# An expert with 97 to 128 tokens as one last block of four units in a mixture-of-experts kernel

### What does this kernel compute?

```python
def _moe(h, router_g, router_e, w1, w3, w2):
    ...
    e_val, e_idx = lax.top_k(jax.nn.softmax(e_logits, axis=-1), TOP_K)
    gate = g_val * e_val / jnp.sum(e_val, axis=-1, keepdims=True)
    expert = g_idx * E_PER_GROUP + e_idx
    ...
    def block(args):
        tok, e = args
        xb = h[tok]
        return (jax.nn.silu(xb @ w1[e]) * (xb @ w3[e])) @ w2[e]
    ...
    y = jnp.zeros((T, D_MODEL), jnp.float32).at[slot_tok].add(
        out.reshape(-1, D_MODEL).astype(jnp.float32) * slot_w[:, None])
```

### Which lines change?

An expert with 97 to 128 tokens is no longer cut. It is worked last, as one block of four units (`WIDE` = 128), number 31. Its first three units come by the usual gather; the fourth by a transfer of its own ahead of POOL's loop (`xg_end`), and DVE turns it ahead of the last `x_flip`. Its up has four units (L2700, 128 products). Its down is eight products of 128 rows by 512 columns, tokens in rows, into banks 0 and 1 (L2709). Its output is not scattered: ACT and DVE each move a 128 x 512 half into `eo_last`, from which the second norm adds it as it did the part's.

So there are 31 blocks of three units and one of four, instead of 32 of three and one of one. The last weights belong to block 31, in set 1. PE's main loop is one turn shorter; blocks 28 and 29 stand behind it in straight code, then the second loop (one turn) does up(30) and down(29), then come down(30), the up of block 31 and its down:

```diff
-                with e.Fori(E1, last) as b:
+                for n in range((E2 - 2) // NSET * NSET + 1, E2):
+                    up(n, n % NSET, n // NSET + 1)
+                    down(n - 1, (n - 1) % NSET, (n - 1) // NSET + 1)
+                with e.Fori(E2, last) as b:
                     up(b, UP_SET, b)
                     down(e.snap(b - 1), DOWN_SET, b)
+                down(e.snap(last - 1), UP_SET, E2 // NSET + 1)
                 e.wait_ge(S["e_xT"], last + 1)
                 e.wait_ge(S["e_hm"], last)
                 for q in range(4):
+                    e.wait_ge(W["w13" + "abcd"[q] + str(END_SET)], 16 * (E1 // NSET + 1))
                     for k in range(2):
...
+                        for r in range(NR + 1):
+                            for j in range(4):
+                                mm = e.matmul(bank[UPB + r][j * CG:(j + 1) * CG, 0:2 * P], xgT[:, 2 * q + k, r * CG:(r + 1) * CG], w13[END_SET][q][:, k, j, :],
+                                              start=(q == 0 and k == 0), stop=(q == 3 and k == 1))
                     mm.then_inc(S["e_up"], 1)
-                down(e.snap(last - 1), UP_SET, E1 // NSET + 1)
                 e.wait_ge(S["e_hT"], last + 1)
...
+                        for d in range(2):
+                            mm = e.matmul(bank[UPB + d][:, :], hT[:, c, :], w2[END_SET][h][:, k, d * 512:(d + 1) * 512], start=(c == 0), stop=(c == 3))
```

SP asks for the weights in the order w2 of block 30, w1/w3 of block 31, w2 of block 31. On ACT and DVE:

```diff
-                with e.Fori(1, last + 1) as b:
+                with e.Fori(1, last) as b:
                     tanh(b)
                     evict(e.snap(b - 1))
+                evict(e.value_load(ends[0:1, 0:1], min_val=E1 - 1, max_val=REST - 2))
+                tanh(last, units=NR + 1)
...
+                e.activation(eo_last[:, 0:512], bank[UPB][:, :], ACT.Copy, scale=tok_last[:, 1:2])
...
+                e.wait_ge(S["e_x_end"], 16)
+                e.transpose(xgT[:, :, BLK:WIDE], xg_end.rearrange("p (k b) -> p k b", b=CG))
                 x_flip(last)
                 gate(before)
                 mark(two_before)
                 h_flip(before)
-                gate(last)
                 mark(before)
-                h_flip(last)
+                gate(last, units=NR + 1)
+                h_flip(last, units=NR + 1)
```

In the routing, the slot of a token follows from its expert's own column, so the tables need fewer forms. Of the 42 small DVE instructions between the one-hot products and `listed` (L2470 to L2513) 16 are left (L2489 to L2505). Six of the removed ones (`far13` to `free2`) now stand earlier in DVE's queue, beside about seven new ones; one of the new ones is 128 x 288:

```diff
+                step(e.scalar_tensor_tensor(el, before_t, float(BLK), bc1(shift, P, NTT, E), ALU.is_ge, ALU.mult))
+                e.tensor_tensor(before_t, before_t, el, ALU.add).then_inc(S["r_before"], 1)
...
+                step(e.tensor_tensor(dest, dest, first_at, ALU.add))
...
+                for t in (source, order):
+                    e.scalar_tensor_tensor(t[0:1, 0:E1], iota[0:1, 0:E1], end_of[0:1, 0:1], iota[0:1, 0:E1], ALU.is_ge, ALU.add)
```

More of the change, by code:

```diff
@@ L2282, in program @@
         before_t = A(P, NTT, E)
-        row = [A(P, E) for _ in range(10)]
+        row = [A(P, E) for _ in range(8)]
         NX = NBMAX - E1
         cmp_ = Arena(one_hots_at)(1, NX, E)
-        oexp, oseq, is_extra, is_main, is_part, behind = [A(1, NX) for _ in range(6)]
-        part_of = A(P, 1)
-        one = [A(1, 1) for _ in range(6)]
-        span_, moved, pick_main = [A(1, E) for _ in range(3)]
-        listed = A(P, 2, NBMAX + 2)
+        oexp, oseq, is_end = [A(1, NX) for _ in range(3)]
+        wide_of = A(P, 1)
+        swapped, end_of = [A(1, 1) for _ in range(2)]
+        first_at = A(P, 2, NTT)
         dest = A(P, 2, NTT)
@@ L2429, in _ @@
-                step(e.tensor_tensor(count, upto_t[:, :, NTT - 1], star, ALU.add))
+                count, until, xblk = upto_t[:, :, NTT - 1], row[6], row[7]
+                step(e.scalar_tensor_tensor(over, count, float(BLK), number, ALU.is_gt, ALU.mult))
+                step(e.scalar_tensor_tensor(over, count, float(WIDE), over, ALU.is_le, ALU.mult))
+                step(e.tensor_reduce(wide_of, over, AX, ALU.max))
+                step(e.tensor_scalar(star, number, wide_of[:, 0:1], None, ALU.is_equal))
@@ L2502, in _ @@
-                e.tensor_scalar(order[0:1, NBMAX:NBMAX + 4], iota[0:1, 0:4], 0.0, float(NBMAX), ALU.mult, ALU.add)
-                for k in range(2):
-                    e.tensor_scalar(ends[0:1, k:k + 1], total, float(E - 1 - k), None, ALU.add)
-                step(e.tensor_scalar(table[0:1, 0:1], total, float(E), None, ALU.add))
-                later = iota[0:1, 0:NOVER]
-                far13, near13, far2, near2 = [A(1, NOVER) for _ in range(4)]
-                e.tensor_scalar(far13, later, 12.0, float(4 * E1 - 11), ALU.mult, ALU.add)
@@ L2509, in _ @@
[L2509 to L2513 removed]
+                turn, total = iota[0:1, 0:NX], row[6][0:1, E - 1:E]
+                step(e.tensor_scalar(swapped, wide_of[0:1, 0:1], 1.0, None, ALU.min))
@@ new lines, in _ @@
+                e.tensor_scalar(table[0:1, 0:1], total, float(E1), None, ALU.add)
+                for k in range(2):
+                    e.tensor_scalar(ends[0:1, k:k + 1], total, float(E1 - 1 - k), None, ALU.add)
+                e.tensor_scalar(order[0:1, NBMAX:NBMAX + 4], iota[0:1, 0:4], 0.0, float(NBMAX), ALU.mult, ALU.add)
+                done[0] += 1
+                step(e.scalar_tensor_tensor(oseq, turn, total, iota[0:1, E:E + NX], ALU.is_lt, ALU.mult))
+                e.scalar_tensor_tensor(order[0:1, E1:NBMAX], is_end, end_of[0:1, 0:1], oseq, ALU.mult, ALU.add)
@@ L2713, in _, with tanh @@
                 last = last_block(e)
-                def tanh(n, first=False):
+                def tanh(n, first=False, units=NR):
                     e.wait_ge(S["e_up"], 4 * n + 4)
@@ L2759, in x_flip, with gate @@
                         e.wait_ge(S["e_up"], 4 * n)
-                    e.transpose(xgT.rearrange("p k (r b) -> p k r b", b=CG), xg.rearrange("p r (k b) -> p k r b", b=CG)).then_inc(S["e_xT"], 1)
-                def gate(n, first=False):
+                    e.transpose(xgT[:, :, 0:BLK].rearrange("p k (r b) -> p k r b", b=CG), xg.rearrange("p r (k b) -> p k r b", b=CG)).then_inc(S["e_xT"], 1)
+                def gate(n, first=False, units=NR):
                     e.wait_ge(S["e_th"], n + 1)
@@ L2788, in _ @@
                 h_flip(0, first=True)
-                before, two_before = [e.value_load(ends[0:1, k:k + 1], min_val=E - 1 - k, max_val=NBMAX - 2 - k) for k in range(2)]
+                before, two_before = [e.value_load(ends[0:1, k:k + 1], min_val=E1 - 1 - k, max_val=REST - 2 - k) for k in range(2)]
                 with e.Fori(1, before) as b:
```

209 lines of the change are left out of this document (95 added, 114 removed).

### Where does the old version spend its time?

How to read it: one execution, slowest core, us unless ns; L and a number is a source line. 1 busy time by engine, 2 the same in 40 slices (tenths; PEclk the granted TensorE clock), 3 DMA queues, 4 the chain that set the end, 5 groups by cost and what they waited for, 6 DMA issues and landing times. The chain is left out here.

```text
span 1472.1 us, 33644 instructions
## 1 busy us (share of the span) xinstructions
PE 1368.9 (93%) x13661; PEld 960.7 (65%) x13661; DVE 671.2 (46%) x1362; ACT 309.4 (21%) x843; POOL 566.1 (38%) x452
## 2 busy tenths in 40 slices
PE   8999999998998999999999858999999989999864
PEld 4678888865566668887777534666666766666641
DVE  4757787842325567666667471112112111111127
ACT  1311011113113444443443100011001001100015
POOL 4212423402223235543334012445545544445435
PEclk9999999999998999999999979999999999999987
DMA  6334333244136232213321199999999999999936
GB/s 250 89 97 99 76 78 102 61 121 160 47 110 245 90 100 80 86 66 115 115 94 44 72 396 376 388 399 399 396 396 404 395 395 398 395 395 395 392 87 237
DMA packets 129606, 318.04 MB, mean 216 GB/s; under 512 B 48120, under 2 KB 86512, under 8 KB 103672
## 3 DMA queue, kind: packets, MB, share of 16 engines
q1 hardware_dynamic: 109720, 294.35, 53.3%
q0 software_dynamic: 18656, 18.15, 5.7%
q10 hardware_dynamic: 1152, 4.52, 0.8%
HBM read 277.05 MB, written 47.74 MB: 221 GB/s over the span
## 5 line engine op out<-in xcount | busy, mean ns | idle before, releaser
L2660 PE MATMUL bank<-sb_arena 128*32 128x256 f32 x6144 | 341.5, 381 | 12.2 <-DVE sb_arena L2768 5.7
L2660 PEld LDWEIGHTS bank<-sb_arena 128*32 128x32 f32 x6144 | 222.9, 111 | 125.4 <-issue 13.2
L515 PE MATMUL bank<-sb_arena 128*128 128x276 f32 x1008 | 235.0, 395 | 0.0
L2631 POOL DMA_INDIRECT d_acc<-sb_arena,sb_oidx x96 | 152.1, 1584 | 194.0 <-ACT sb_arena L2726 166.0
L515 PEld LDWEIGHTS bank<-sb_arena 128*128 128x128 f32 x1008 | 191.0, 190 | 44.0
L2676 PE MATMUL bank<-sb_arena 128*32 128x256 f32 x3072 | 172.9, 379 | 7.7 <-ACT sb_arena L2726 7.6
L2676 PEld LDWEIGHTS bank<-sb_arena 128*32 128x32 f32 x3072 | 110.6, 110 | 66.4 <-ACT sb_arena L2726 9.9
L2624 POOL DMA_INDIRECT sb_arena<-d_x,sb_idx x99 | 102.6, 1037 | 109.4 <-DVE sb_idx L2754 51.8
L2773 DVE TENSOR_SCALAR sb_oidx<-sb_slot 128x3 int32 x32 | 5.6, 174 | 286.1 <-DMA d_acc<-sb_arena,sb_oidx 285.7
L2726 ACT ACTIVATE sb_arena<-bank,sb_arena 128x256 f32<-128x256 f32 x96 | 38.5, 472 | 397.1 <-DVE sb_arena L2774 387.7
L1281 PE MATMUL bank<-sb_arena 128*128 128x512 f32 (+1 forms) x256 | 119.7, 596 | 0.0
(11 more groups left out here) (420 smaller groups left out, 1842.5 us busy)
## 6 DMA issues: line engine op xcount, KB each, us to landing
sb_arena<-w SPq DMA_DIRECT2D x192, 1024.0 KB, 28.1
sb_arena<-w_conv SPq DMA_DIRECT2D x28, 512.0 KB, 4.8
sb_arena<-d_conv SPq DMA_DIRECT2D x7, 1792.0 KB, 7.3
d_conv<-sb_arena SPq DMA_DIRECT2D x22, 512.0 KB, 3.3
sb_arena<-d_gam SPq DMA_DIRECT2D x8, 768.0 KB, 5.2
d_x<-sb_arena SPq DMA_DIRECT2D x9, 512.0 KB, 2.6
sb_arena<-xT ACTq DMA_DIRECT2D x8, 552.0 KB, 9.3
sb_arena<-w_out SPq DMA_DIRECT2D x8, 512.0 KB, 7.9
```

The costliest lines, as they stand in the source:

```text
L515: last = e.matmul(bank[at + t][:, 0:HT // 2], weights[:, k, :], x[:, k, HT // 2 * t:HT // 2 * t + HT // 2], start=(k == 0), stop=(k == HK ...
L2631: e.indirect_dma_start(rows_out, bass.IndirectOffsetOnAxis(ap=oidx[:, r:r + 1], axis=0), eo[:, r, :], None, bounds_check=LAST_ROW, oob_is_ ...
L2660: mm = e.matmul(bank[UPB + r][j * CG:(j + 1) * CG, 0:2 * P], xgT[:, 2 * q + k, r * CG:(r + 1) * CG], w13[s][q][:, k, j, :], start=(q == 0 ...
```

### How long did it take before?

| | |
|---|---|
| Median of 3 runs | 1469.42 us (1469.12 to 1469.8) |
| The profiled execution: its own time, its span | 1473.97 us, 1472.1 us |
| PE busy in the span | 1368.9 us (93%) |
| DVE, ACT, POOL busy | 671.2 us (46%), 309.4 us (21%), 566.1 us (38%) |
| Mean granted clock of PE, as a share of 2.4 GHz | 0.969 |
| Read from memory, written | 277.05 MB, 47.74 MB |

### What was expected?

Taken as bound: the expert stage's loop of evictions, scatters and marks, 16.46 us a turn. Second norm starts 2.3 us later, then gains 1.5: +0.8, 1474.8 us profiled; less 4.55 over the median, 1470.2 us, range 1464.5 to 1475.0.

### Did it help?

New time over old: 1.0030, so close to no change.

The changed kernel takes **1473.76 us** (median of 20 runs, 1468.98 to 1477.39), the kernel before 1469.37 (20 runs, 1462.88 to 1472.37): a ratio of 1.0030, 95% interval 1.0021 to 1.0039, or 4.4 us more. The prediction was 1470.2 us, between 1464.5 and 1475.0; the time lies within, but on the slower side, 3.6 us above the point.

What follows compares the result with a forecast made beforehand.

Steps and rivals of the forecast that it cites:

- The wait ahead of down(30): End of expert stage: PE stands still 8 to 12 us until evict(29), which needs the scatter of block 28.
- 10.7 against 1.3 us: Scatter landings before the change: 10.7 us while weights stream, 1.3 us with the weights in; called ten times as much.
- The rest of PE's chain: From down(30) through block 31's up, gate, last down and output to the change of stage: second norm starts at 1435.6.
- rival 2: PE's clock falls ahead of the last down: +2.0 there, +0.8 at down(30), +1.5 in the second norm; 1474.5 us; chance 0.14.
- The second norm: After the expert stage: PE's clock should be up, so 1.5 us less, or nothing if it has fallen.
- Routing: DVE ahead of the expert stage: 4.2 us saved less 2.6 added, 1.6 us gained, between 1.0 and 2.5.
- I carry 1.6 through to evict(29): Scatter loop of the expert stage: the routing's 1.6 us gain arrives whole, putting evict(29) at 1399.5.
- the pause moves ahead of up(28): PE's 3.40 us pause moves with its loop's end; some 5 us of PE's time with the slower clock, changing nothing.
- a sign of being wrong: Prediction wrong if evict(29) starts much before 1399, or the scatter loop turns at another pace than 16.5 us.
- Rival 1: The wait ahead of down(30) does not bite, block 28's scatter landing in about 2 us: 1459.4 us; chance 0.14.
- Rival 3: No expert has 97 to 128 tokens, or two have more than 96: a block more, 1487 us; chance 0.02.
- Same or slower: Whole kernel against the one before: same, within 0.2% or 2.9 us, 0.47; slower 0.29; faster 0.24.

Runs made afterwards that it cites:

- up_between: Changed kernel with up(31) back between down(29) and down(30), and tanh and gate of block 31 ahead of evict(30) and mark(30): 1462.37 us, ratio 0.9968.
- hold_clock: Changed kernel with 40 products of no use on PE ahead of down(30) and 10 ahead of the last down: 1501.21 us, ratio 1.0208.
- no_pause: Changed kernel with PE's main loop run 10 times instead of 9, so up(28) to down(29) run in it: 1470.28 us, ratio 1.0013.
- a_small: Changed kernel with each weight load split in two, rows of 4 KB for 8 KB: 1480.77 us, ratio 1.0095.

### Why was the prediction right, and where it was not?

- **The wait ahead of down(30)**: right. Forecast 8 to 12 us, released by the eviction, and that by the scatter; measured 10.91 and 12.12. down(30) was to start 1.45 us behind evict(29): 1395.30 - 1393.85. up_between shows that this rest takes what the change gains. (In its working, 10.7 against 1.3 us is eight times, not ten.)
- **The rest of PE's chain**: right in sum. From evict(29) to the second norm I had 36.1 us (1435.6 - 1399.5), measured were 36.5 and 37.3. Term by term: down(30) 7.4 with its clock, measured 7.21 (8.11 in the second profile); the up 13.8, measured 14.00; tanh, gate and flip 3.2, measured 3.00; the last down 7.9 with its clock, measured 8.83; output and change of stage 2.4, measured 2.19 on PE. The clock of the last down is the one mis-sized: 1.8 us by hold_clock, not 1.0. So the fall of rival 2 did come, at 0.8 of the 2.0 us that it put on top; the other half, a second norm without gain, did not.
- **The second norm**: right, -1.1 us for -1.5, for the reason given: full clock, no wait for PE.
- **Routing**: right in kind, too small in size. To evict(0) the second profile has -2.6 us for a forecast of -1.6, at most -2.5, and the six other profiles with this routing, 8 KB rows ahead of the stage and 10.57 us for up(0) have -2.6 to -2.9; the first has only -1.2, since up(0) there took 12.26 us instead of 10.57 in a fall of the clock.
- **The step that failed** is "I carry 1.6 through to evict(29)", with its ground, that the pause moves ahead of up(28) and that "the scatter loop does not contain it". It did move to up(28). But what moved is not only a pause: blocks 28 and 29 stand in straight code now, and the loop turned slower from there, by 4.0 us in four turns, at another pace than the 16.5 us that the prediction named as a sign of being wrong. no_pause shows that it is this code that does it: with both blocks back in the loop the four turns take 66.9 us. That it comes about by the packets in which the code is loaded, through the DMA engines on which the scatters land, is inferred only. evict(29) came 1.7 us later than before by the table's means, not 1.6 earlier; these 3.3 us are the larger part of the 4.6 by which the profiles miss the forecast of +0.8 (3.6 by the medians of the runs).
- **Rival 1** (landing in about 2 us) was wrong for the reason that the rows gave; a_small bears out the turns of the two queues. Rival 3 did not arise: 93 evictions are 31 blocks of three units, as the change has it.
- **Same or slower**: 4.4 us is beyond the 0.2% that I called no change, so the case to which I gave 0.29 came true, and the likeliest did not.

### What carries over to other kernels?

A wait that costs nothing may do so because other work stands in front of it: when that work goes, or moves behind the wait in the same queue, the whole wait shows, and putting independent work back between the two is worth more than the instructions that were saved (9 us here). Where two loads share the DMA engines, look at the row size of the large one when the small one lands late. Where code is peeled off a loop, look at the other engines and transfers beside it too, not only at the engine that runs it.
